# A two-layer streaming encoder on eight cores: when the second ConvFFN's first weights are asked for, and when its second input tile is transposed

## What was changed

GpSimd's queue now waits for both transposes of tile 14's output (`s_OT[0]` at 256) before it asks for the first seven blocks. It asks for blocks 9 and 10 at column group 3, behind the transposes of tile 15's output (`s_OT[1]`), and no more at group 6. SyncE's queue asks for the transposed input of ConvFFN 1's second tile (`f1.sp_T(e, 1)`) only once the two parts of the down weights have landed, behind the loads of the first two residual tiles.

```diff
@@ pool
         for i in range(NTILE - 1):
             b.pool_tile(e, i)
         e.wait_ge(self.s_pre_f, 16 * 33)
+        e.wait_ge(b.s_OT[0], 32 * 8)
         e.wait_ge(b.s_pV, 64)
         self.pool_win1(e, 0)
         self.pool_win1(e, 1)
@@ pool, ConvFFN 1, tile 0
             if j in (4, 5):
                 b.norm.pool_power(e, 26 + j)
+            if j == 3:
+                e.wait_ge(b.s_OT[1], 32 * 8)
+                self.pool_win1(e, 9)
+                self.pool_win1(e, 10)
             if j == 6:
                 e.wait_ge(b.s_wo, 64)
                 self.pool_win1(e, 6)
                 self.pool_win1(e, 7)
-                self.pool_win1(e, 9)
-                self.pool_win1(e, 10)
@@ sp
         b.wait_h_stored(e, 31)
-        f1.sp_T(e, 1)
         for t in range(8):
...
             f1.sp_hr(e, 4 * t)
             f1.sp_hr(e, 4 * t + 1)
+            if t == 0:
+                e.wait_ge(f1.s_wd, 32)
+                f1.sp_T(e, 1)
```

## What the kernel has to compute

```python
h = h + gmlp_mixer(rmsnorm(h, a_norm_g), ...)            # layer 0, mixer A
h = h + conv_ffn(rmsnorm(h, f_norm_g[0]), ...)           # first ConvFFN
k, v = split(rmsnorm(h, kv_norm_g) @ w_kv)
h = h + chunk_attention(rmsnorm(h, b_norm_g), k, v, w_q, rel_bias, w_o)   # layer 1, mixer B
h = h + conv_ffn(rmsnorm(h, f_norm_g[1]), ...)           # second ConvFFN
return rmsnorm(h, final_norm_g)

def conv_ffn(h, w_in, conv_w, conv_b, w_down):           # 1024 -> 2 x 2816 -> 1024
    a = causal_depthwise_conv3(h @ w_in, conv_w) + conv_b
    up, gate = split(a)
    return (silu(gate) * up) @ w_down
```

## The kernel as it stood

| what | us |
|---|---|
| median of 3 runs | 3016.72 (2868.18, 3016.72, 3367.69) |
| the profiled execution, its own time | 2892.81 |
| its span (slowest core, core 4) | 2891.3 |
| TensorE busy | 2799.9 (97%) |
| VectorE, ScalarE, GpSimd busy | 1793.7, 1377.8, 766.6 |
| chain that ended last | PE 94%, DMA 3%, issue 1% |

### Profiler output for the unedited kernel

One profiled execution on the slowest core, in us unless ns is written; L12 is line 12 of the kernel. 1 busy time (PEld: TensorE's weight loads), 2 busy tenths in 40 slices (PEclk: granted clock), 3 DMA queues, 4 the chain that ended last, 5 costly groups with the idle time before them and its releaser, 6 DMA issues.

```text
span 2891.3 us, 51400 instructions; the slowest of 8 cores (2851.1 to 2891.3 us)
## 1 busy us (share of the span) xinstructions
PE 2799.9 (97%) x17598; PEld 1473.2 (51%) x17864; DVE 1793.7 (62%) x2513; ACT 1377.8 (48%) x2441; POOL 766.6 (27%) x1163
## 2 busy tenths in 40 slices
PE   6999999999999999998999999959999999999998
PEld 3666654444444444445666666634444444444444
DVE  3655557757658568565555555537585585675764
ACT  3444444535436345353566456636363353453543
POOL 3222233324324334230000000003242232332322
PEclk9999999999999999999999999979999999999999
DMA  9555697866545545486545654484402012022011
GB/s 178 142 125 135 140 161 140 143 118 74 123 84 84 117 60 109 122 177 146 116 100 113 129 118 101 106 140 144 141 15 73 27 47 74 11 64 74 1 59 44
DMA packets 286645, 294.52 MB, mean 102 GB/s; under 512 B 174898, under 2 KB 221234, under 8 KB 284084
## 3 DMA queue, kind: packets, MB, share of 16 engines
q1 hardware_dynamic: 225012, 224.10, 30.3%
q0 software_dynamic: 61232, 66.59, 17.0%
q10 hardware_dynamic: 144, 0.52, 0.1%
HBM read 197.85 MB, written 126.35 MB: 112 GB/s over the span
## 4 chain that ended last, share of the span: by engine, by line
PE 94%; DMA 3%; issue 1%; SPq 0%; DVE 0%; ACT 0%; POOL 0%; POOLq 0%; DVEq 0%; ACTq 0%
PE ps L817 42%; PE ps L834 21%; PE ps L387 4%; PE ps L1171 4%; PE ps L1129 4%; PE ps L1144 4%; PE ps L1158 4%; PE ps L361 3%; PE ps L350 3%; PE ps L1216 3%; PE ps L1193 2%; DMA big<-big 1%; DMA big<-a_w_in 1%; PE ps L375 0%; PE ps L376 0%
## 5 line engine op out<-in xcount | busy, mean ns | idle before, releaser
L817 PE MATMUL ps<-big 128*128 128x512 bf16 x5518 | 1213.2, 379 | 7.9 <-DVE big L1499 1.9
L817 PEld LDWEIGHTS ps<-big 128*128 128x128 bf16 x5632 | 550.9, 98 | 665.9 <-issue 2.4
L956 POOL TENSOR_TENSOR big<-big 128x512 bf16<-128x512 f32 x352 | 452.4, 1285 | 645.8 <-ACT big L869 636.8
L834 PE MATMUL ps<-big 128*128 128x512 bf16 x2759 | 607.4, 379 | 3.0
L860 ACT ACTIVATE big<-ps,big 128x512 f32<-128x512 f32 x704 | 542.6, 774 | 126.2 <-PE ps L817 125.8
L913 DVE SCALAR_TENSOR_TENSOR big<-ps,big 128x510 f32<-128x510 f32 x704 | 526.9, 748 | 73.3
L910 DVE SCALAR_TENSOR_TENSOR big<-ps,big 128x511 f32<-128x511 f32 x704 | 525.3, 746 | 61.5 <-ACT big L860 11.5
L132 ACT ACTIVATE big<-big 128x1024 bf16<-128x1024 f32 x192 | 202.7, 1056 | 539.2 <-DVE big L921 255.3
L834 PEld LDWEIGHTS ps<-big 128*128 128x128 bf16 x2816 | 275.5, 98 | 332.3
L140 POOL TENSOR_SCALAR big<-big 128x1 f32<-128x1 f32 x192 | 65.4, 341 | 1397.1 <-ACT big L132 1394.6
L921 DVE TENSOR_TENSOR big<-ps,big 128x1024 f32<-128x1024 f32 x64 | 78.4, 1225 | 450.4 <-PE ps L834 326.1
(11 more groups left out here) (88 smaller groups left out, 1893.7 us busy)
## 6 DMA issues: line engine op xcount, KB each, us to landing
hmid<-big SPq DMA_DIRECT2D x96, 512.0 KB, 3.0
big<-hmid SPq DMA_DIRECT2D x64, 512.0 KB, 4.5
big<-hin SPq DMA_DIRECT2D x32, 512.0 KB, 5.9
xf<-big SPq DMA_DIRECT2D x64, 256.0 KB, 2.7
big<-hmid SPq DMA_DIRECT2D x16, 1024.0 KB, 7.2
hout<-big SPq DMA_DIRECT2D x32, 512.0 KB, 2.9
big<-f_w_in POOLq DMA_DIRECT2D x22, 512.0 KB, 9.5
win<-f_w_in POOLq DMA_DIRECT2D x22, 512.0 KB, 9.0
```

Source lines behind the costliest of these rows:

```text
L817: ins = e.matmul(c.bank(b + half), lhsT=W[:, k, c0:c0 + 128], rhs=self.hnT[t % 2][:, k, :], start=(k == 0), stop=(k == 7))
L834: ins = e.matmul(c.bank(u + half), lhsT=self.gated[:, k, b * 128:(b + 1) * 128], rhs=self.Wd[:, k, half * 512:(half + 1) * 512], start=(k ...
L956: e.tensor_tensor(out=self.gated[:, j, :], in0=self.accG[n % 3], in1=self.accU[n % 3], op=ALU.mult).then_inc(self.s_prod, 1)
```

## Forecast, written ahead of the run

TensorE was taken to bound the kernel almost everywhere, except a transfer at attention's end on core 4; removing its 33.25 us wait and about 1.7 us of cold matmuls gave 2892.8 - 35 = 2858 us, range 2847 to 2882.

## Measured

Faster: a run takes 0.55% less time than it did.

| | kernel before | changed kernel |
|---|---|---|
| median | 2878.55 us (9 runs, from 2867.3) | 2858.81 us (9 runs, from 2855.64) |
| ratio | 1 | 0.9945, 95% interval 0.9931 to 0.9959 |
| profiled execution, own time | 2892.81 us | 2860.07 us |
| TensorE's wait for tile 14's transposes, cores 0 to 7 | 19.4, 2.6, 3.0, 14.6, 33.3, 15.8, 5.2, 0 us | none on any core |

The changed kernel is 0.55% faster, which is clear of the measurement and small.

A forecast was written before the change was run, and what follows sets the result against it.

The forecast's parts named there:

- TensorE is held by tile 14's transposes, and these by the weight blocks: End of attention, core 4: transposes issued behind three 1 MB blocks; ahead of all seven they land some 10 us after issue.
- The size: 33.25 us of wait and 1.7 us of cold matmuls on core 4: Tile 14's product: the wait and about 7 x 0.24 us of cold matmuls go, 2892.8 - 35 = 2858 us.
- Core 7, which did not wait, shows what is left: Same 38 us on core 7: TensorE worked 35.78 of them without the wait, and its span is 2851.1 us.
- The blocks come about 10 us later and TensorE does not notice: After tile 14's product begins: block 0 is needed some 15 us later, at about 1930 on core 4, and should make it.
- The strongest way to the other side: the delayed 7 MB run into tile 15's transposes: Issued 6 us before their product: a wait of 30 us and more, weights 10 us late, about 2905 us; milder, 5 to 15.
- The two other moves change nothing that TensorE waits for: Blocks 9 and 10 and the second input tile: needed far later, so moving them changes no wait of TensorE.

## Afterwards

### Why the prediction was right, and which step was mis-sized

The prediction was 2858 us, and the changed kernel took 2858.81 us, 0.55% less than before. **The main cause, shown by taking one line in and out:** GpSimd's queue asked for 3 MB of ConvFFN 1's weights 1.7 us ahead of the two DMA transposes of attention tile 14's output, and for 4 MB more while they ran; TensorE then waited for the transposes, 33.3 us on the slowest core. With GpSimd's wait for the transposes alone added to the kernel before, it ran at 0.9943 (0.9926 to 0.9960) of its time; with that wait alone taken out of the changed kernel, at 0.9998 (0.9978 to 1.0019).

Point by point:

- *TensorE is held by tile 14's transposes, and these by the weight blocks.* Right. The transposes landed 5.0 to 8.4 us after their issue once the blocks came behind them, against 7.9 to 37.5 us before; the prediction had said some 10 us, a little too many. The page DMA: Bandwidth & Descriptors of the Trainium skill, section Queues, rings and completion order, states that each DMA engine takes turns between queues, one packet at a time. The case fits it as far as this: transposes are delayed by what another queue asks for, ahead of them or while they run. It is not the whole of it, as the last section shows.
- *The size: 33.25 us of wait and 1.7 us of cold matmuls on core 4.* Right for the profiled execution. The cold part was reckoned with seven matmuls, of which there are eight, and measured a little more: from the start of tile 14's product to ConvFFN 1's first matmul core 4 took 15.4 us before (1948.43 to 1963.87) at a granted clock of 0.50, the 1.2 GHz level, for its first 4 us, and core 1 takes 13.5 us now (1917.58 to 1931.11) at 2.4 GHz throughout; that is 1.9 us. Of profiled execution to profiled execution the gain is 32.7 us. In the median it is about 16 us (0.55% of 2878.55), because the longest wait differs from execution to execution, and the slowest core counts; the prediction saw this in the lowest time of before. Without the wait the time no longer depends on it, so 2858 us could be forecast from the one profiled execution. Comparable runs of the kernel before spread from 2866.73 to 2900.45 us, and with the added wait taken out again the longest wait of the profiled execution was 16.9 us, not 33.3.
- *Core 7, which did not wait, shows what is left.* Right within 7.4 us: 2851.1 us there before, and all cores at 2852.9 to 2858.5 us now. The figure of 2858 us came from core 4's sum, and core 7 is a check on it. The wait and the cold start make 35 of the 40.2 us between the two cores; the other 5 us are no more than the 5.6 us that still lie between cores without any such wait.
- *The blocks come about 10 us later and TensorE does not notice.* That it does not notice is right; that the blocks come later holds for three of the seven. Measured from the issue of the transposes, the first three were asked for 8.6 to 12.1 us later than before; on core 4 they landed within 10.4 us, and ConvFFN 1's first matmul began at 1926.37, over 20 us after their request at 1903.57. The other four were not delayed at all: they were asked for 13.2 and 17.1 us after the issue in both kernels, as GpSimd waits there for TensorE's last use of their memory.
- *The strongest way to the other side: the delayed 7 MB run into tile 15's transposes.* It did not happen, but it was close. Over the cores the last block landed between 5.9 us before the start of the transposes' issue (core 7) and 1.2 us behind it (core 2), and the transposes landed within 3.4 us. The danger was real, and its price is the term that was mis-sized. With five of the seven blocks asked for together with them, TensorE waited 12.4 to 16.0 us for them on every core and the kernel took 2874.86 us, where the prediction had "30 us and more" and 2905 us; all seven blocks together with them were not tried.
- *The two other moves change nothing that TensorE waits for.* Right for the time, not quite for the waits. With the added wait alone TensorE still waited once for a weight block, up to 2.0 us, on seven of the eight cores; with the two moves on none. The transposed second input tile takes 6.1 us to land on core 4 where it is asked for behind the down weights, and took 38.2 us before and 41.2 us with the added wait alone. The times of the two kernels, 2855.64 to 2860.52 us and 2857.57 to 2860.92 us, cannot be told apart.

### What to carry to other kernels

A transpose by DMA that is on the path goes ahead of bulk loads that have slack, and the bulk loads wait for its landing, even when another engine's queue issues them (GpSimd's against SyncE's in this kernel); here one wait of an engine without work at that point was worth 16 us. Look, on every core, for the next short transfer that the delayed loads may meet: core 4 had 5.8 us to spare here and core 2 none, and with five of the blocks asked for at that transfer most of the gain was lost (0.9982 of before, 0.9956 to 1.0007). When the cores of one program differ by more than a per cent, compare the waits core by core first: here the fastest core, which did not wait, told within 7.4 us what the fix would give.

### What the runs showed of the hardware

**Bulk loads slow the issue of transposes too, not only their landing.** SyncE's queue spent 4.3 to 6.3 us on tile 14's two transposes with no block ahead of them (changed kernel and the added wait alone), and 12.5 to 16.3 us with three blocks ahead, 24.9 us on core 4 of the kernel before. Five blocks asked for 0.4 us behind the start of issuing on tile 15's did less: 2.7 to 5.3 us of issue, against 2.6 to 3.3 us in the changed kernel. The section Issuing engines are not separate DMA queues, on the page DMA: Bandwidth & Descriptors of the Trainium skill, says that DMAs of all issuing engines run on the same 16 engines and interleave; that transposes from SyncE's queue are held up by blocks from GpSimd's agrees with it. Issue is put there as usually small beside the transfer. Here the measurement differs: on core 4 of the kernel before it was 24.9 of the 49.3 us from the first request to the landing (1898.58 to 1947.9).

**The longest delay is more than a fair share of the traffic explains, and its cause stays open.** This is core 4 of the kernel before during the wait, with all engines' columns; DMA share and GB/s are the last two.

```profile
1912.00:1920.00 8.00, 2.69 (x40) 2.10 (x36) 2.15 (x6) 2.96 (x3) 1.90 (x4) 0.94 1.54 132
1920.00:1932.00 12.00, 0.00 (x0) 0.00 (x0) 0.00 (x0) 0.00 (x0) 0.00 (x0) 0.50 1.25 58
1932.00:1948.00 16.00, 0.00 (x0) 0.00 (x0) 0.00 (x0) 0.00 (x0) 0.00 (x0) 0.50 0.80 151
```

For 12 us the DMA engines counted as more than fully busy (a share of 1.25) and moved 58 GB/s, where the blocks went at 362 GB/s in the changed kernel. If the transposes had only taken turns with the blocks, all should have been over soon after 1922: an estimate from 362 GB/s, by which the last 2 MB, asked for at 1915.71, take 6 us. They landed at 1947.9. Not the transposes alone were slow. The first three blocks had landed alike on all eight cores, the last of them 14.0 to 18.1 us after its request, but the four later blocks landed 35.9 to 38.8 us after theirs on core 4:

```profile
DMA to landing us min/median/max: 35.9/37.3/38.8
```

On cores 0, 3 and 5, which waited 14.6 to 19.4 us, it was 18.1 to 25.9 us, and on the four cores that waited 5.2 us or less 6.4 to 12.3 us. So the cores part only in what was under way after the first three blocks, and there blocks and transposes are slow together. Why core 4 got this, and core 7, with the same requests in the same order, had no wait at all, was not found out. Traffic of other cores is a candidate that no run here isolated.
